# Opening of a two-layer decoder step in half stages over k, with x loaded first

**Profile.** How to read it: one execution, slowest core, us unless ns; L and a number is a source line. 1 busy time by engine, 2 the same in 40 slices (tenths; PEclk the granted TensorE clock), 3 DMA queues, 4 the chain that set the end, 5 groups by cost and what they waited for, 6 DMA issues and landing times.

```text
span 1334.6 us, 25458 instructions
## 1 busy us (share of the span) xinstructions
PE 1305.6 (98%) x10250; PEld 1207.9 (91%) x10250; DVE 740.8 (56%) x1462; ACT 571.1 (43%) x858; POOL 71.1 (5%) x137
## 2 busy tenths in 40 slices
PE   6899999999999999999999899999999999999999
PEld 3688898888898889989999799999999999999998
DVE  2445577665778786756444854544444455454442
ACT  3443355465646555564333634333333333333332
POOL 5000002000011111100000000000000000000000
PEclk9899999999999999999999999999999999999999
DMA  9999896465566667577797264655646454544552
GB/s 311 332 374 339 293 338 210 160 202 192 195 220 202 242 213 247 183 254 265 258 351 234 68 229 143 205 179 169 208 140 215 136 155 128 163 153 143 166 164 64
DMA packets 200932, 281.80 MB, mean 211 GB/s; under 512 B 9738, under 2 KB 164659, under 8 KB 200195
## 3 DMA queue, kind: packets, MB, share of 16 engines
q1 hardware_dynamic: 192802, 258.71, 58.3%
q0 software_dynamic: 4720, 18.89, 4.2%
q10 hardware_dynamic: 3306, 2.72, 0.7%
HBM read 269.66 MB, written 12.47 MB: 211 GB/s over the span
## 4 chain that ended last, share of the span: by engine, by line
PE 93%; DVE 3%; DMA 2%; ACT 1%; issue 1%; ACTq 0%; DVEq 0%
PE pproj L658 15%; PE pproj L659 15%; PE pproj L660 15%; PE pproj L676 8%; PE pproj L678 7%; PE pproj L677 7%; PE bank L633 7%; PE pproj L726 2%; PE pproj L727 2%; PE pproj L728 2%; PE pproj L770 1%; PE bank L935 1%; DMA raw<-in_even_w_in 1%; DMA acts<-in_state_conv 1%; PE bank L990 1%; PE bank L963 1%
## 5 line engine op out<-in xcount | busy, mean ns | idle before, releaser
L1657 DVE TENSOR_TENSOR wl<-raw,wh 128x1024 fp32r<-128x1024 f32 x180 | 219.6, 1225 | 275.7 <-ACT wh L1201 273.9
L658 PE MATMUL pproj<-hh,wh 128*128 128x320 f32 x1152 | 357.2, 310 | 0.0
L660 PE MATMUL pproj<-hh,wl 128*128 128x320 f32 x1152 | 356.0, 309 | 0.0
L659 PE MATMUL pproj<-hl,wh 128*128 128x320 f32 x1152 | 355.9, 309 | 0.0
L1201 ACT ACTIVATE wh<-raw 128x1024 fp32r<-128x1024 f32 x180 | 190.2, 1058 | 343.4 <-PE pproj L660 332.5
L658 PEld LDWEIGHTS pproj<-hh,wh 128*128 128x128 f32 x1152 | 216.2, 188 | 4.2 <-issue 4.1
L659 PEld LDWEIGHTS pproj<-hl,wh 128*128 128x128 f32 x1152 | 216.3, 188 | 0.0
L660 PEld LDWEIGHTS pproj<-hh,wl 128*128 128x128 f32 x1152 | 216.2, 188 | 0.0
L1220 ACT ACTIVATE wh<-raw 128x1024 fp32r<-128x1024 f32 x116 | 122.2, 1056 | 200.5 <-PE pproj L678 137.1
L676 PE MATMUL pproj<-hh,wh 128*128 128x320 f32 x640 | 206.3, 322 | 0.0
L678 PE MATMUL pproj<-hh,wl 128*128 128x320 f32 x640 | 198.2, 310 | 0.0
(11 more groups left out here) (353 smaller groups left out, 1679.0 us busy)
## 6 DMA issues: line engine op xcount, KB each, us to landing
adaw<-in_ada_w SPq DMA_DIRECT2D x152, 512.0 KB, 7.0
raw<-in_odd_w_in SPq DMA_DIRECT2D x128, 512.0 KB, 3.8
raw<-in_even_w_in SPq DMA_DIRECT2D x104, 512.0 KB, 5.1
ada<-in_ada_w SPq DMA_DIRECT2D x32, 512.0 KB, 9.2
raw<-in_even_w_out SPq DMA_DIRECT2D x32, 512.0 KB, 5.5
raw<-in_odd_w_out SPq DMA_DIRECT2D x32, 512.0 KB, 3.5
s<-in_state_hgrn POOLq DMA_DIRECT2D x8, 512.0 KB, 5.6
out_sh_s<-s POOLq DMA_DIRECT2D x8, 512.0 KB, 4.3
```

The costliest lines, as they stand in the source:

```text
L658: mm(out, wh[:, q, k, cs], oph[:, kk, :], start=(kk == 0), stop=False)
L659: mm(out, wh[:, q, k, cs], opl[:, kk, :], start=False, stop=False)
L660: last = mm(out, wl[:, q, k, cs], oph[:, kk, :], start=False, stop=(kk == KC - 1))
L1657: tt(wl[:, q], raw[:, q], wh[:, q].bitcast(F32), ALU.subtract).then_inc(lo_ready, 1)
```

**Starting point.**

| | us |
|---|---|
| median of 3 runs | 1334.52 (1333.13 to 1335.96) |
| the profiled execution | 1336.26 |
| its span in the profile | 1334.6 |
| TensorE matmul busy | 1305.6 (98%) |
| TensorE weight load busy | 1207.9 (91%) |
| VectorE busy | 740.8 (56%) |
| ScalarE busy | 571.1 (43%) |
| mean DMA rate | 211 GB/s |

**Computes.**

```python
def run_trunk(x, c, ...):                     # 256 prompt rows and 8 x 8 sample rows, D = 2048
    cond = silu(c)                            # one row per sequence, 9 in all
    for layer in range(2):
        mod = cond @ ada_w[layer] + ada_b[layer]
        shift, scale, gate = split(mod, 3)
        h = rms_norm(x, norm_w[layer]) * (1 + scale) + shift
        if layer == 0:
            out = even_mixer(h, ...)          # h @ w_in, window attention beside a gated recurrence, @ w_out
        else:
            out = odd_mixer(h, ...)           # h @ w_in, short gated convolution, @ w_out
        x = x + gate * out
```

**Change tried.** Stage 0 is cut in two halves over k: group 0 of the modulation is read as two halves of eight pieces, each piece with two k tiles and half the columns, and a half of the pieces gives two tiles of h. The first half of the eight units' products (two k tiles) runs as a pass of its own, with the second half of the pieces between its units; the other two k tiles are a second pass, with the pieces of the next group in it. The sums of the second pass are added by VectorE, eight additions more. x is loaded first, c on ScalarE's queue; the squares of x are summed along its rows in the natural layout and put on a diagonal, and the transposed tiles are copied by VectorE and ScalarE in turn, the samples apart. The loads of the pieces are issued further ahead of the weights, and the pieces are run in fewer, longer groups.

```diff
-ADA_AT = {1: [0, 0, 0, 4, 7, 10, 13, 16, 16], 2: [0, 3, 6, 9, 12, 14, 16, 16, 16], 3: [0, 3, 6, 9, 12, 14, 16, 16, 16]}
-ADA_LOAD = {1: [0, 4, 4, 7, 10, 13, 16, 16, 16], 2: ADA_AT[2], 3: ADA_AT[3]}
+ADA_AT = {0: [8, 8, 10, 10, 13, 13, 16, 16, 16], 1: [0, 0, 2, 2, 6, 6, 10, 16, 16], 2: [0, 0, 3, 3, 7, 7, 12, 16, 16],
+          3: [0, 0, 3, 3, 7, 7, 12, 16, 16]}
+ADA_LOAD = {0: [8, 10, 12, 14, 16, 16, 16, 16, 16], 1: [0, 3, 6, 9, 12, 16, 16, 16, 16], 2: [0, 3, 6, 9, 12, 14, 16, 16, 16],
+            3: [0, 3, 6, 9, 12, 14, 16, 16, 16]}
...
+        if S == 0:
+            half, k = divmod(4 * G + s, 8)
+            return [w_ada[0][:, 2 * k + e, :].rearrange("p (z c) -> p z c", z=3)[:, 0:2, UC * half:UC * half + UC] for e in range(2)]
...
+        if G < 4:
+            return [buf[:, 2 * e:2 * e + 2, :] for e in range(2)]
...
+    def half_tile(buf, u):
+
+        return buf[:, u % 4, 2 * (u // 4):2 * (u // 4) + 2]
...
-        sp.dma_start(cnat[0:1, 0, :], a["c_prompt"]).then_inc(s_cin, 16)
-        sp.dma_start(cnat[1:NSEQ, 0, :], a["c_sample"]).then_inc(s_cin, 16)
         for t in range(2):
-            sp.dma_start(xnat[:, t, :], a["x_prompt"][0, t * P:(t + 1) * P, :]).then_inc(s_xin, 16)
-        sp.dma_start(xnat[0:NS, 2, :], a["x_sample"].rearrange("b j d -> (b j) d")).then_inc(s_xin, 16)
+            sp.dma_start(xnat[:, t, :], a["x_prompt"][0, t * P:(t + 1) * P, :]).then_inc(s_x[t], 16)
+        for e in range(2):
+            sp.dma_start(xnat[NS * e:NS * e + NS, 2, 0:D // 2],
+                         a["x_sample"].rearrange("b j d -> (b j) d")[:, D // 2 * e:D // 2 * e + D // 2]).then_inc(s_x[2], 16)
...
+            if n < NA:
+                sp.wait_ge(a_lo, n + 1)
+                sp.dma_start(half_tile(raw, n), w_in0[:, 2:4, ds(early[u][1], UC)]).then_inc(s_wh[n], 16)
+                return
+            sp.wait_ge(lo_ready, n - 3)
             sp.dma_start(raw[:, n % 4], w_in0[:, QK * kq:QK * kq + QK, ds(early[u][1], UC)]).then_inc(s_wq[n % 4], 16)
...
+        def load_half(u):
+
+            sp.dma_start(half_tile(raw, u), w_in0[:, 0:2, ds(early[u][1], UC)]).then_inc(s_wh[u], 16)
+
+        for cc in range(8):
             load_ada_chunk(cc)
+        for u in range(3):
+            load_half(u)
+        for u in range(NA):
+            for cc in range(ADA_LOAD[0][u], ADA_LOAD[0][u + 1]):
+                load_ada_chunk(cc)
+            if u + 3 < NA:
+                load_half(u + 3)
...
+        def half_piece(cc, buf):
+
+            half, c = divmod(cc, 8)
+            w = buf.rearrange("p (k j a) c -> p k j (a c)", k=2, j=2).rearrange("p k j (b c) -> p k (j b) c", b=2)
+            for e in range(2):
+                k = 2 * c + e
+                for j in range(4):
+                    last = mm((bank[0], bank[3])[half][32 * j:32 * j + 32, 0:P], cond[:, k, :], w[:, e, j, :],
+                              start=(k == 0), stop=(k == 15), skip_group_check=True)
+            last.then_inc(ada_used, 1)
...
+            ks = range(2 * (n // 4), 2 * (n // 4) + 2) if n < NA else range(QK)
             for m in range(2):
                 out = pproj[:, 2 * (n % 2) + m, 0:T]
                 cs = slice(m * P, m * P + P)
                 if m and between is not None:
                     ada_select(between)
-                for k in range(QK):
-                    kk = QK * kq + k
+                for k in ks:
+                    kk = 2 + k - ks[0] if n < NA else QK * kq + k
                     if m == 0 and k % 2 == 0:
                         pe.wait_ge(h_ready, kk + 2)
-                    mm(out, wh[:, n % 4, k, cs], hh[:, kk, :], start=(k == 0), stop=False)
+                    mm(out, wh[:, n % 4, k, cs], hh[:, kk, :], start=(k == ks[0]), stop=False)
                     mm(out, wh[:, n % 4, k, cs], hl[:, kk, :], start=False, stop=False)
-                    last = mm(out, wl[:, n % 4, k, cs], hh[:, kk, :], start=False, stop=(k == QK - 1))
+                    last = mm(out, wl[:, n % 4, k, cs], hh[:, kk, :], start=False, stop=(k == ks[-1]))
...
+        def half_quarter(u, between):
+
+            if u >= 2:
+                pe.wait_ge(a_free, u - 1)
+            pe.wait_ge(a_lo, u + 1)
+            pe.wait_ge(h_ready, 2)
+            for m in range(2):
+                out = pproj[:, 2 * (u % 2) + m, 0:T]
+                cs = slice(m * P, m * P + P)
+                if m and between:
+                    ada_select_half(1)
+                for k in range(2):
+                    w, wlow = half_tile(wh, u)[:, k, cs], half_tile(wl, u)[:, k, cs]
+                    mm(out, w, hh[:, k, :], start=(k == 0), stop=False)
+                    mm(out, w, hl[:, k, :], start=False, stop=False)
+                    last = mm(out, wlow, hh[:, k, :], start=False, stop=(k == 1))
+            last.then_inc(a_used, 1)
...
+        def x_pair(j):
+
+            if j >= 4:
+                pe.wait_ge(xc_dve, j - 3)
+            for e in range(2):
+                for t in range(2):
+                    c = 2 * j + e
+                    last = tr(pproj[:, j % 4, SEQ * e + P * t:SEQ * e + P * t + P], xnat[:, t, c * P:c * P + P], ident[:])
+            last.then_inc(s_xt, 1)
+
+        def x_samples(g):
+
+            for n in range(4):
+                c = 4 * g + n
+                last = tr((bank[3], bank[1])[g][:, n * P:n * P + P], xnat[:, 2, c * P:c * P + P], ident[:])
+            last.then_inc(s_xt, 1)
+
+        for t in range(2):
+            pe.wait_ge(s_x[t], 16)
+        for j in range(4):
+            x_pair(j)
+        pe.wait_ge(s_x[2], 32)
+        pe.wait_ge(vecs_done, 1)
+        for g in range(2):
+            x_samples(g)
+        for j in range(4, KC // 2):
+            x_pair(j)
+        pe.wait_ge(cond_done, 1)
+        for cc in range(2):
+            ada_chunk(cc)
+        norm_sum(0)
         pe.wait_ge(s_scin, 16)
+        pe.wait_ge(xc_dve, 5)
         for c in range(KC):
-            last = tr(bank[3][:, 16 * c:16 * c + 16], scnat[:, 0, c * P:c * P + P], ident[0:16, 0:16])
+            last = tr(bank[3][:, 16 * c:16 * c + 16], scnat[:, c * P:c * P + P], ident[32:48, 32:48])
         last.then_inc(s_tp, 1)
-        pe.wait_ge(s_xin, 48)
-        pe.wait_ge(cond_done, 1)
-        for j in range(KC // 2):
-            if j >= 2:
-                pe.wait_ge(xc_act, 2 * j - 2)
-            for e in range(2):
-                c = 2 * j + e
-                for t in range(3):
-                    r = P if t < 2 else NS
-                    last = tr(pproj[:, 2 * (j % 2) + e, t * P:t * P + r], xnat[0:r, t, c * P:c * P + P], ident[0:r, 0:r])
-            last.then_inc(s_xt, 1)
-            if j >= 4:
-                ada_chunk(j - 4)
-        ada_first(1)
-        pe.wait_ge(consts, 2)
-        norm_sum(0)
-        for G in range(2, 4):
-            ada_first(G)
-        pe.wait_ge(vecs_done, 1)
-        ada_select(0)
-        pe.wait_ge(xc_act, KC)
-        for n in range(2):
-            early_quarter(n)
+        for cc in range(2, 8):
+            ada_chunk(cc)
+        ada_select_half(0)
+        pe.wait_ge(s_tpe, 3)
+        for u in range(NA):
+            for cc in range(ADA_AT[0][u], ADA_AT[0][u + 1]):
+                ada_chunk(cc)
+            half_quarter(u, u == ADA_END[0])
...
+        for t in range(3):
+            act.wait_ge(s_x[t], 32 if t == 2 else 16)
+            if t:
+                act.wait_ge(x_ss, t)
+            w = D if t < 2 else D // 2
+            A(junk[:, 0:w], xnat[:, t, 0:w], ACT.Square, accum_out=xss[:, t:t + 1]).then_inc(x_ss, 1)
...
+        def half_ada_evac(half):
+
+            act.wait_ge(ada_used, 8 * half + 8)
+            A(adas[:, P * half:P * half + P], (bank[0], bank[3])[half][:, 0:P], ACT.Copy).then_inc((a_out, ada_out)[half], 1)
...
-        ada_evac(0)
-        split_early(0)
-        for j in range(2):
-            modulate(0, j, j)
-        split_early(1)
-        split_early(2)
+        for j in range(6, KC // 2):
+            x_pair(j)
+        act.wait_ge(s_tp, 3)
+        A(sct[:], bank[3][:, 0:256].rearrange("p (c r) -> p c r", c=KC), ACT.Copy).then_inc(s_tpe, 3)
+        half_ada_evac(0)
+        split_half(0)
+        modulate(0, 0, 0)
+        split_half(1)
+        split_half(2)
+        for u in range(NA):
+            if u >= 1:
+                first_partial(u - 1)
+            if u == ADA_END[0]:
+                half_ada_evac(1)
+            if u + 3 < NA:
+                split_half(u + 3)
+            else:
+                split_early(u + 3 - NA)
+            if u == ADA_END[0]:
+                modulate(0, 1, 1)
+        first_partial(NA - 1)
...
-        V.memset(ssq, 0.0).then_inc(sqr, 1)
-        for j in range(KC // 2):
-            dve.wait_ge(h_sq, 2 * j + 2)
-            for e in range(2):
-                dve.wait_ge(sqr, 2 * j + e + 1)
-                tt(ssq, ssq, xsq[:, j % 2, e, :], ALU.add).then_inc(sqr, 1)
+        tt(fold, ident[:, 0:NS], ident[:, NS:P], ALU.add).then_inc(x_diag, 1)
+        for j in range(4):
```

(168 more changed lines are left out.)

16 lines of the change are left out of this document (7 added, 9 removed).

**Effect.** Change in run time: +0.24%.

The changed kernel takes 1337.34 us (median of 12 runs, 1335.63 to 1339.64) against 1333.97 for the kernel before in the same comparison: a ratio of 1.0024, 95% interval 1.0016 to 1.0032. It is slower by about 3.3 us. The profiled execution took 1337.29 us, its span is 1335.6. (The profiled execution of the kernel before was 1336.26, some 2 us above the median, with a clock of 0.97 in 200 to 250 us where the changed kernel has 1.00; so the two spans differ by less than the times do.)

The account below looks back on a forecast made before the run. In the first 150 us the bound was when TensorE's products begin and whether loads then keep up. 10 us earlier, less 2 for TensorE's work and 3 for load waits, gave 5 us gained: 1329.5 us, range 1324 to 1336.5.

Parts of the forecast that it names:

- The earlier start: Opening: x shared between ScalarE and VectorE, natural-layout squares, eight half pieces; first product at about 37 us, 10 earlier.
- TensorE's own work grows by 2 us: First 150 us: extra 64 matmuls cost nothing to 4 us; 2 taken, with the wait for the second half of h.
- 3 us of new waits for loads: Half stage 1: 10 MB need 27 us, TensorE spends about 19; stage 0 covers part, 3 us waits for ada pieces.
- 10 - 2 - 3 = 5: First 150 us: 10 us from the earlier first product, less 2 for TensorE's work and 3 for load waits: 5 us.
- reordering opens further gaps: Rival: loads truly limit to 150 us, gaps repay the gain with 3 us more, 1337.5 us; slower given 0.13.

**Why the prediction was wrong.**

The main cause of the measured loss is the order in which the modulation's pieces run in stages 2 and 3. With that order alone undone the changed kernel took 1334.18 us, 0.9996 of the kernel before (0.9985 to 1.0008), where the whole change has 1.0024 (1.0016 to 1.0032). With that order alone put into the kernel before, it was 0.13% slower (0.02 to 0.24). The order does not explain the whole miss: 5 us were forecast to be gained, and with the order undone the kernel only drew level. The rest of the lead was used up by the start of stage 2, by work and waits that the change brought with it. (Stages are counted as the changed kernel runs them: 0 and 1 are the two halves of the first four k tiles, with 192 products together, stage 2 is the next four k tiles, 3 and 4 the last eight.)

**The earlier start was right, and larger than forecast.** The prediction had the first product at about 37 us, 10 us earlier; it came at 33.13 instead of 47.10, 14.0 us earlier. It took 12.3 us for forty transposes of x, at the pace of the kernel before; shared between two engines they ran from 15.39 to 22.59, 7.2 us.

**"TensorE's own work grows by 2 us" was mis-sized.** The prediction took the second half of the pieces of group 0 out of the time ahead of the first product, and never put it back. It now stands between products, 1.63 + 1.45 + 1.45 = 4.5 us each from its first piece to the next product. Work that is moved behind the first product still has to be paid. The extra matmuls themselves cost little: 64 of half width take 2.20 us where 32 whole ones took 1.93. The price that the prediction used for a piece, 0.25 us, is a slip: the trace has 24 matmuls in 1.50 us for three pieces, eight to a piece where the program has four, so a piece is 0.5 us. TensorE's work in stage 1, which it put at 19 us, would so have been 23.

**"3 us of new waits for loads" came near in size, but not in kind:** 0.97 + 2.29 + 0.67 = 3.9 us in stages 0 and 1, and none of them is a wait for a piece of the modulation, which is what the prediction expected. The first is for ScalarE's copy of sums, behind its work for the second half of h, which the prediction had in its 2 us. The second is for VectorE's sums, which stand in its queue behind the split of weights that landed late; the third for ScalarE's copy behind such weights. That the size fits is in part luck. Of the 10.1 us that are lost up to the 192nd product (a lead of 14.0 at the first, 3.8 then), 1.7 remain after these two terms: by the starts in the timelines the products themselves took 33.8 us against 32.3 and the selects 0.2 more. The lower clock is not the reason, as some two dozen products ran 0.27 us apart in either kernel; what is, stays open.

**The step that failed is the sum, 10 - 2 - 3 = 5:** 10 us for the earlier start, less 2 for TensorE's added work and 3 for waits. It ended at the end of stage 1, where 3.8 us were indeed left because its errors offset one another, and it put what comes after at nothing. The new order in stages 2 and 3 it had only among the ways to the other side ("reordering opens further gaps"). Measured in the profiled executions, stage 2 took 5.3 us more than before (44.21 against 38.96): a wait of 2.85 us for h at its start, and a lower clock after it, at which the first 24 products took 6.5 us instead of 3.7. The rest took 1.8 us more: three waits for h of 0.54, 0.61 and 0.55 us. So 14.0 - 4.5 - 3.9 - 1.7 - 5.3 - 1.8 = -3.2 us. These are terms of single executions, and where the clock falls is not the same in each: with the new order stage 2 took 44.2, 43.6 and 41.1 us in three kernels with half stages, with the old order 39.9, 40.3 and 40.1.

**How the order does it.** In the kernel before three pieces run ahead of the first products of a stage, and the last piece of a group three quarters ahead of the next stage, its select two and a half. In the new order the first quarter of a stage has no piece, and the last piece and the select come one quarter later. So the chain from the select to h has less work of TensorE to hide behind. At the start of stage 2 of the changed kernel h is late for another reason: weights sent at 69.94 us landed 8.51 us later, and VectorE split them ahead of the modulation. With the order undone the first product of that stage started at the same time (86.44 against 86.45), but TensorE did not wait: half of the 2.85 us was filled by three pieces, the other half by a stage 1 that ended 1.4 us later in that execution. In the kernel before, with no weights late there, the new order left stage 2 as long as it was (38.85 us).

From there on the order makes its own delay. Buffers of pieces come free in fewer, later bursts: no piece ran from 78.1 to 93.4 us, the loader stood for 8.6 us, the rate in 90 to 105 us fell from 375 to 223 GB/s, and the weights behind it were sent and landed late. Put into the kernel before, the order made the same hole (220 GB/s). There the chain showed the late weights ahead of the modulation in VectorE's queue, hence late h and waits of 0.6, 0.6 and 0.5 us. How much is due to the hole and how much to the shorter cover, no run separates.

The loader's part fits the Trainium skill, "DMA: Bandwidth & Descriptors", section "Anatomy of one DMA — SWDGE (gpsimd) path": a wait on a semaphore is made by the issuing sequencer before the transfer is sent, and the DMA engines only consume their queues. The trace agrees on SyncE's queue, in the changed kernel with 4.2 MB less to load: the rate fell to 215 GB/s in 45 to 60 us while the loader stood 8.1 us at a buffer.

After the wait of 2.85 us the granted clock was 0.54 from 85.5 to 93 us, near the lower level of 1.2 GHz. The lower clock fits the Trainium skill, "TensorE: Matmul & The Clock Gate", section "HAM oscillation — how this bites in real kernels": waits for loads between short runs of matmuls put the array back to its lower clock. The trace agrees in part: here the wait was for h, and with half of group 1 unread a wait of the same 2.85 us was followed by six products at the full clock, 0.147 us apart, and the clock fell only at a further wait of 0.61 us.

**Why the lead is lost even with the old order.** The strongest way against the forecast was that the loads are the true limit to 150 us and that the reordering opens further gaps in them, for 1337.5 us; 1337.34 was measured. The gaps are there. That the loads are the limit fits the time up to the start of stage 2, whose first product came 3.1 us sooner (83.32) with 4.2 MB less to load; it does not fit what follows, as 0.28% came back with the order undone and the same bytes. By 80 us the changed kernel had moved data at a mean 325 GB/s against 330: its opening fills the queues better, but it reads the half pieces in runs of 1 KB at 340 to 349 GB/s, and in runs of 2 KB they came at 368 to 372. TensorE started 14 us sooner on data that arrived no sooner. With half of group 1 unread as well as the old order the kernel took 1331.95 us, 0.9979 (0.9969 to 0.9988). With the old order, all bytes, and only the sequence of loads in stage 1 altered, so that the weights go sooner, it took 1333.13 us, 0.9983 of the kernel before (0.9975 to 0.9992): a gain of about 2.3 us, some half of the forecast. There the wait moved from the sums to the pieces, and whether that sequence adds to the old order alone is open.

**What to carry to other kernels.**

A start that is moved ahead is worth only what the loads behind it can follow: compare the bytes that have landed by the end of the opening, not the time of the first product. Where loads go out through one queue and wait for buffers, the place at which a buffer is consumed is also the place at which the next weights are sent for; long pauses between consumers open holes in the transfers some microseconds later. Before pieces are grouped, ask what they covered: a chain over other engines at the start of a stage needs independent work in front of it.

**What the runs showed of the hardware.**

Reading half pieces in runs of 1 KB went at a DMA share of 1.10 and 340 to 349 GB/s; the same bytes in runs of 2 KB at 1.06 to 1.07 and 368 to 372. A higher busy share thus went with fewer bytes. Narrower matmuls of pieces were nearly half as long: 64 with 128 columns in 2.20 us, 34 ns each, against 60 ns with 256 columns (32 in 1.93 us), as the trace counts them, with two entries for each f32 matmul that the program issues on a piece.
